# A gMLP, conv FFN and chunk attention trunk on 8 cores: where the gMLP phase asks for its norm rows, where ScalarE norms them, and where the spatial weights are loaded

## The chip, the cores and the metric

The kernel runs on the 8 cores of one Trainium2 chip. Each core takes two of the 16 sequences, 4096 rows of 1024 numbers, and the cores do not exchange anything. The metric is the device time of the slowest core in microseconds (us).

Engines: PE is TensorE (PEld is its weight load), DVE is VectorE, ACT is ScalarE, POOL is GpSimd, SP is SyncE, which only issues DMAs here.

## What is computed

```python
def rmsnorm(x, g):
    y = xf * lax.rsqrt(jnp.mean(xf * xf, axis=-1, keepdims=True) + EPS)
    return y * g

def gmlp_mixer(h, w_in, v_norm_g, w_s, b_s, w_out):   # layer 0, blocks of 128 rows
    z = jax.nn.gelu(h @ w_in)                          # 1024 -> 2048
    u, v = jnp.split(z, 2, axis=-1)
    v = rmsnorm(v, v_norm_g)
    w = jnp.where(mask[None], w_s, 0)                  # 8 groups of 128x128
    s = jnp.einsum('gij,bnjgc->bnigc', w, v) + b_s
    return (u * s) @ w_out

h = h + gmlp_mixer(rmsnorm(h, a_norm_g), ...)          # gMLP phase
h = h + conv_ffn(rmsnorm(h, f_norm_g[0]), ...)         # first conv FFN
k, v = split(rmsnorm(h, kv_norm_g) @ w_kv)
h = h + chunk_attention(rmsnorm(h, b_norm_g), k, v, ...)
h = h + conv_ffn(rmsnorm(h, f_norm_g[1]), ...)         # second conv FFN
return rmsnorm(h, final_norm_g)
```

The conv FFN is a gated MLP (1024 to 2 x 2816 and back) with a causal convolution of width 3. The change touches the first line of these four, the gMLP phase, alone.

## The kernel before

The program is written by hand, engine by engine: each of the five engines has its list of instructions, and semaphores tie them. Four phases follow each other: gMLP (class `PhaseA`), conv FFN, attention, conv FFN. Activations are bf16 in the matmuls, the residual stream is f32 in DRAM (`hin` at first, then `hmid`).

**The gMLP phase** works in 16 tiles t of 256 rows, that is two blocks b of 128 rows. The block number is m = 2t + b. Per tile PE does:

- T(t), `pe_pair`, L96: 16 transposes of the normed rows `xn`, two blocks;
- U(t), `pe_U`, L342: 64 matmuls of 256 columns, the gate part u, in two halves;
- V(t), `pe_V`, L353: 32 matmuls of 512 columns, the value part v, in two blocks;
- S(t), `pe_S`, L367: 16 spatial matmuls with the transposed spatial weights `wsT`;
- O(t), `pe_O`, L379: 32 output matmuls of 512 columns.

PE's order in the loop (`pe`, L309 to L322) is S(t), U(t+1), V(t+1), T(t+2), O(t). The transposes are thus two tiles ahead of the output. PSUM is a ring of four units of two banks; each use of a unit waits for the release of the use four before it (`Ring`, L220). The order in which `PhaseA.__init__` counts the uses is the order in which PE takes them.

**ACT** norms rows in pairs (`act_pair`, L204: two squares with a sum, L142, and two scales, L201, between which POOL computes the reciprocal root, L147 and L150). It does two gelus for U (`act_u`, L404) and, for each block of V, a gelu (`act_v`, L412) and a square (L142). In the loop (L391 to L398) the order is U gelus of t+1, norms of pair t+2, V gelus of t+1.

**DVE** copies the transposes to `hnT` with the gain (L102), norms the values (`dve_vn`, L463), adds the spatial bias (L471), multiplies by u (L478) and adds the residual (`dve_residual`, L487). Before its loop it also copies the transposed spatial weights (L425), zeroes their masked part (L427) and scales two small parameters (L118, L119).

**SP** asks for the norm rows (`sp_norm`, L183), for the residual rows (`sp_residual`, L188) and for the stores (`sp_store`, L191), in one list; what stands behind a wait is asked for after it. There are two buffers `hn` for norm rows and two `hr` for residual rows and results. `sp_norm(m)` waits until block m-2 has been scaled, `sp_residual(m)` until block m-2 has been stored, and the store of a block waits for its residual sum. In the loop (L544 to L551) the order is norm rows of tile t+2, residual rows of tile t, stores of tile t. The last two pairs of norm rows, 16 and 17, are `hmid` rows for the conv FFN.

**POOL** issues the weight loads, which cast f32 to bf16 on the way: the two halves of Wu (L494), the spatial weights `a_w_s` (L498), Wv (L502), Wo (L505, L506), and from tile 1 to tile 11 two pieces of the FFN's weights per tile (L822).

Of the kernel before, what the change touches and what calls it, by code (L numbers as in the profile page):

```python
# [242 lines left out]
class PhaseA:  # L243
# [4 lines left out]
    def __init__(self, core, rows, ring, w):  # L248
        self.core, self.rows, self.ring, self.w = core, rows, ring, w
        c = core  # L250
        self.Wu = c.at(ZONE_D, [8, 1024], BF16)
        self.Wv = c.at(ZONE_D + 16384, [8, 1024], BF16)
        self.Wo_a = c.at(ZONE_D + 32768, [6, 1024], BF16)
        self.v = [c.at(ZONE_G + 4096 * i, [1024], F32) for i in range(2)]
        self.prod = c.at(ZONE_G + 8192, [8, 256], BF16)
        self.wsT = c.at(ZONE_G + 12288, [8, 128], BF16)
        self.bsb = c.at(ZONE_G + 14336, [8, 128], F32)
        self.Wo_b = c.at(ZONE_G + 18432, [2, 1024], BF16)
        self.u = c.at(ZONE_G + 22528, [8, 256], F32)
        self.vn = [c.at(ZONE_G + 30720 + 2048 * i, [1024], BF16) for i in range(2)]  # L260
        self.hnT = c.at(rows.hnT_at, [8, 256], BF16)
        self.wsb = c.at(ZONE_W + 21 * 4096 + 2048, [8, 128], BF16)
        self.gvb = c.row_gain
        self.vnorm = Power(c, "a_vnorm")

        self.s_wu = c.sems("a_wu_in", 2)
        self.s_wv = c.sem("a_wv_in")
        self.s_wo = c.sem("a_wo_in")
        self.s_row = c.sem("a_row_params_in")
        self.s_ws = c.sem("a_ws_in")  # L270
        self.s_wsT_pe = c.sem("a_wsT_pe")
        self.s_wsT = c.sem("a_wsT")
        self.s_U = c.sem("a_U")
        self.s_u = c.sem("a_u")
        self.s_V = c.sem("a_V")
        self.s_v = c.sem("a_v")
        self.s_vn = c.sem("a_vn")
        self.s_S = c.sem("a_S")
        self.s_Sb = c.sem("a_S_bias")
        self.s_prod = c.sem("a_prod")  # L280
        self.s_O = c.sem("a_O")
        self.s_h = c.sem("a_h")
        ring.use(rows.s_hnT, 2, "T", 0)
        ring.use(self.s_wsT, 1, "wsT")
        self.count_uv(0)
        ring.use(rows.s_hnT, 4, "T", 1)
        for t in range(self.NTL):
            ring.use(self.s_prod, 2 * t + 1, "S", t, 0)
            ring.use(self.s_prod, 2 * t + 2, "S", t, 1)
            if t + 1 < self.NTL:  # L290
                self.count_uv(t + 1)
            ring.use(rows.s_hnT, 2 * (t + 2) + 2, "T", t + 2)
            ring.use(self.s_h, 2 * t + 1, "O", t, 0)
            ring.use(self.s_h, 2 * t + 2, "O", t, 1)
# [14 lines left out]
    def pe(self, e):  # L309
        e.wait_ge(self.core.s_ident, 3)  # L310
        self.rows.pe_pair(e, self.ring, 0)
        self.pe_wsT(e)
        self.pe_U(e, 0)
        self.pe_V(e, 0)
        self.rows.pe_pair(e, self.ring, 1)
        for t in range(self.NTL):
            self.pe_S(e, t)
            if t + 1 < self.NTL:
                self.pe_U(e, t + 1)
                self.pe_V(e, t + 1)  # L320
            self.rows.pe_pair(e, self.ring, t + 2)
            self.pe_O(e, t)  # L322
# [61 lines left out]
    def act(self, e):  # L384
        self.rows.act_pair(e, 0)
        self.act_u(e, 0, 0)
        self.act_u(e, 0, 1)
        self.rows.act_pair(e, 1)
        self.act_v(e, 0, 0)
        self.act_v(e, 0, 1)  # L390
        for t in range(self.NTL):  # L391
            if t + 1 < self.NTL:
                self.act_u(e, t + 1, 0)
                self.act_u(e, t + 1, 1)
            self.rows.act_pair(e, t + 2)
            if t + 1 < self.NTL:
                self.act_v(e, t + 1, 0)
                self.act_v(e, t + 1, 1)  # L398

# [19 lines left out]
    def dve(self, e, f0):  # L419
        c = self.core  # L420
        c.dve_ident(e)
        e.wait_ge(c.s_ga, 16)
        self.dve_hnT(e, 0)
        e.wait_ge(self.s_wsT_pe, 1)
        e.tensor_copy(out=self.wsT, in_=c.bank_bf(2 * self.ring.unit("wsT"))).then_inc(self.s_wsT, 1)  # L425
        e.wait_ge(self.s_wsT, 1)
        e.memset(self.wsT[64:128, :, 0:64], 0.0).then_inc(self.s_wsT, 1)  # L427
        c.dve_scale_params(e)
        e.wait_ge(self.s_row, 32)
        self.dve_vn(e, 0, 0)  # L430
        self.dve_hnT(e, 1)
        self.dve_vn(e, 0, 1)
        for t in range(self.NTL):
            self.dve_bias(e, t, 0)
            self.dve_bias(e, t, 1)
            self.dve_prod(e, t, 0)
            self.dve_prod(e, t, 1)
            if t + 1 < self.NTL:
                self.dve_vn(e, t + 1, 0)
            if t + 2 < self.NTL:  # L440
                self.dve_hnT(e, t + 2)
            elif t + 2 == self.NTL:
                f0.dve_halo(e, 0, (self.s_V, 2 * self.NTL))
                f0.dve_hnT(e, 0, 0, self.ring.unit("T", t + 2))
            else:
                f0.dve_hnT(e, 0, 1, self.ring.unit("T", t + 2))
            if t + 1 < self.NTL:
                self.dve_vn(e, t + 1, 1)
            self.dve_residual(e, t, 0)
            self.dve_residual(e, t, 1)  # L450
# [39 lines left out]
    def pool(self, e, f0):  # L490
        w = self.w
        self.core.pool_consts(e)
        for s in range(2):
            e.dma_start(out=self.Wu[:, :, s * 512:(s + 1) * 512],  # L494
                        in_=w["a_w_in"][:, s * 512:(s + 1) * 512].rearrange("(k p) n -> p k n", p=128)
                        ).then_inc(self.s_wu[s], 16)
            if s == 0:
                e.dma_start(out=self.wsb, in_=w["a_w_s"].rearrange("g i j -> i g j")).then_inc(self.s_ws, 16)  # L498
        self.rows.power.pool_power(e, 0)
        self.rows.power.pool_power(e, 1)  # L500
        for h in range(2):
            e.dma_start(out=self.Wv[:, 4 * h:4 * h + 4, :],  # L502
                        in_=w["a_w_in"][512 * h:512 * h + 512, 1024:2048].rearrange("(k p) n -> p k n", p=128)
                        ).then_inc(self.s_wv, 16)
        e.dma_start(out=self.Wo_a, in_=w["a_w_out"][0:768, :].rearrange("(k p) n -> p k n", p=128)).then_inc(self.s_wo, 16)  # L505
        e.dma_start(out=self.Wo_b, in_=w["a_w_out"][768:1024, :].rearrange("(k p) n -> p k n", p=128)).then_inc(self.s_wo, 16)  # L506
        self.rows.power.pool_power(e, 2)
# [26 lines left out]
    def sp(self, e):  # L534
# [6 lines left out]
                    in_=w["a_b_s"][0].partition_broadcast(128)).then_inc(self.s_row, 16)  # L541
        rows.sp_norm(e, 2)
        rows.sp_norm(e, 3)
        for t in range(self.NTL):  # L544
            rows.sp_norm(e, 2 * (t + 2))
            rows.sp_norm(e, 2 * (t + 2) + 1)
            rows.sp_residual(e, 2 * t)
            rows.sp_residual(e, 2 * t + 1)
            for b in range(2):
                e.wait_ge(self.s_h, 2 * t + b + 1)  # L550
                rows.sp_store(e, 2 * t + b)  # L551
# [967 lines left out]
```

## Time and profile before

| what | us |
|---|---|
| median of 3 runs | 3250.29 |
| the three runs | 3250.29, 3053.93, 3250.74 |
| the profiled execution | 3054.32 |
| its span, slowest core (core 4) | 3052.8 |
| spans of the 8 cores | 3027.7 to 3052.8 |
| PE busy in the span | 2922.2 (96%) |
| DVE, ACT, POOL busy | 1863.6, 1452.5, 704.2 |

Busy time counts an engine's instructions from start to end; a busy PE is not PE at its peak. The waits view names, for each line of an engine, what ended its idle time: total us, times, longest. A timeline row is start, duration, engine, line, then what it wrote and read, and in brackets the idle time before it. A DMA issue is short; its time to landing is listed apart. PEclk is the granted clock of TensorE, 1.00 being full speed.

### The profile page before, as it was taken

How to read it: one execution, taken by the hardware profiler on the slowest of the kernel's cores; microseconds unless marked ns; L12 is line 12 of the kernel's file. 1: busy time of each engine (PE TensorE's matmuls, PEld its weight loads, DVE VectorE, ACT ScalarE, POOL GpSimd, SP SyncE). 2: the span in 40 equal slices, each digit the busy share in tenths (PEclk: the TensorE clock that was granted, in tenths of full speed). 3: DMA queues.
4: the chain of work that ended last, by engine and by line, in shares of the span. 5: the costliest groups of instructions: out<-in, count | busy, mean ns of one | idle time of the engine just before them, and what ended most of it. 6: DMA issues, size and time to landing. Idle time of an engine off the chain costs nothing.

```text
span 3052.8 us, 63332 instructions; the slowest of 8 cores (3027.7 to 3052.8 us)
## 1 busy us (share of the span) xinstructions
PE 2922.2 (96%) x23453; PEld 2094.1 (69%) x23656; DVE 1863.6 (61%) x2725; ACT 1452.5 (48%) x2084; POOL 704.2 (23%) x1023
## 2 busy tenths in 40 slices
PE   4989989999999999999999999998999999999998
PEld 3555558678677687686666766666786776776875
DVE  1444447566566576574666676666675775765764
ACT  2344445345354354371555645555453553543643
POOL 1111114132132132141010100123232332322322
PEclk9999999999999999999999999999999999999999
DMA  8666646201101102184121222249412021021111
GB/s 158 142 148 164 175 147 132 77 31 61 70 29 70 70 23 76 70 153 104 70 82 59 71 88 81 83 83 196 91 70 71 14 84 70 15 84 44 41 56 42
DMA packets 119565, 258.84 MB, mean 85 GB/s; under 512 B 11488, under 2 KB 57824, under 8 KB 119136
## 3 DMA queue, kind: packets, MB, share of 16 engines
q1 hardware_dynamic: 57024, 205.23, 18.6%
q0 software_dynamic: 62240, 49.55, 12.0%
q8 instruction: 195, 3.19, 0.4%
q14 instruction: 106, 0.87, 0.1%
HBM read 237.19 MB, written 67.11 MB: 100 GB/s over the span
## 4 chain that ended last, share of the span: by engine, by line
PE 83%; DMA 6%; issue 4%; DVE 3%; ACT 3%; POOL 1%; SPq 0%; ACTq 0%; DVEq 0%; POOLq 0%
PE ps L668 39%; PE ps L682 19%; PE ps L1083 7%; PE ps L1075 7%; DMA big<-hin 4%; PE ps L1109 3%; PE ps L1143 2%; PE ps L96 2%; PE ps L379 2%; DMA big<-a_w_in 1%; PE ps L353 1%; PE ps L342 1%; ACT big L142 1%; DVE big L487 1%; ACT big L1202 1%
## 5 line engine op out<-in xcount | busy, mean ns | idle before, releaser
L668 PE MATMUL ps<-big 128*128 128x258 bf16 x11264 | 1243.2, 273 | 3.4 <-DVE big L779 3.4
L668 PEld LDWEIGHTS ps<-big 128*128 128x128 bf16 x11264 | 1093.1, 97 | 154.3 <-issue 6.0
L717 ACT ACTIVATE big<-ps,big 128x512 f32<-128x512 f32 x704 | 543.9, 774 | 670.7 <-PE ps L668 667.4
L839 POOL TENSOR_TENSOR big<-big 128x512 bf16<-128x512 f32 x352 | 449.3, 1277 | 1000.6 <-ACT big L724 1000.6
L682 PE MATMUL ps<-big 128*128 128x512 bf16 x2752 | 604.4, 379 | 3.4
L776 DVE SCALAR_TENSOR_TENSOR big<-ps,big 128x512 f32<-128x512 f32 x704 | 526.5, 748 | 128.6 <-ACT big L717 109.8
L779 DVE SCALAR_TENSOR_TENSOR big<-ps,big 128x512 f32<-128x512 f32 x704 | 528.3, 750 | 75.4 <-DVE big L776 2.8
L682 PEld LDWEIGHTS ps<-big 128*128 128x128 bf16 x2816 | 274.1, 98 | 322.2
L1202 ACT ACTIVATE big<-ps 128x512 bf16<-128x512 f32 (+2 forms) x368 | 289.0, 818 | 293.6 <-PE ps L1109 248.4
L142 ACT ACTIVATE big<-big 128x1024 bf16<-128x1024 f32 x192 | 201.9, 1052 | 341.3 <-DVE big L787 282.6
L787 DVE TENSOR_TENSOR big<-ps,big 128x1024 f32<-128x1024 f32 x64 | 78.4, 1224 | 454.0 <-PE ps L682 361.2
L1075 PE MATMUL ps<-big 128*128 128x256 bf16 x2048 | 246.6, 275 | 10.7 <-ACT big L1187 8.0
L147 POOL TENSOR_SCALAR big<-big 128x1 f32<-128x1 f32 x192 | 36.7, 191 | 928.3 <-ACT big L142 922.6
L1083 PE MATMUL ps<-big 128*128 128x512 bf16 x991 | 238.5, 379 | 3.8 <-DVE big L1271 1.3
L1075 PEld LDWEIGHTS ps<-big 128*128 128x128 bf16 x2048 | 200.6, 99 | 49.8 <-issue 13.4
L724 ACT ACTIVATE big<-big 128x512 f32<-128x512 f32 x352 | 218.1, 620 | 32.9 <-DVE big L779 32.9
L102 DVE TENSOR_TENSOR big<-ps,big 128x1024 bf16<-128x1024 bf16 x160 | 188.1, 1216 | 17.0 <-PE ps L96 16.6
L463 DVE SCALAR_TENSOR_TENSOR big<-big 128x1024 bf16<-128x1024 f32 x32 | 40.9, 1279 | 230.8 <-POOL big L150 230.8
L1083 PEld LDWEIGHTS ps<-big 128*128 128x128 bf16 x1024 | 97.8, 98 | 108.6 <-issue 2.8
L201 ACT ACTIVATE big<-big 128x1024 bf16<-128x1024 f32 x128 | 145.7, 1140 | 2.6 <-issue 0.5
L96 PE MATMUL ps<-big 128*128 128x128 bf16 x1280 | 95.0, 223 | 45.9 <-ACT big L201 44.3
L404 ACT ACTIVATE big<-ps 128x1024 f32<-128x1024 f32 x32 | 32.7, 1023 | 202.6 <-DVE big L478 133.5
(70 smaller groups left out, 1940.0 us busy)
## 6 DMA issues: line engine op xcount, KB each, us to landing
big<-hmid SPq DMA_DIRECT2D x192, 512.0 KB, 4.0
hmid<-big SPq DMA_DIRECT2D x96, 512.0 KB, 2.9
big<-hin SPq DMA_DIRECT2D x64, 512.0 KB, 7.8
big<-f_w_in POOLq DMA_DIRECT2D x43, 512.0 KB, 13.9
hout<-big SPq DMA_DIRECT2D x32, 512.0 KB, 2.8
big<-f_w_down POOLq DMA_DIRECT2D x22, 512.0 KB, 33.8
big<-a_w_in POOLq DMA_DIRECT2D x4, 1024.0 KB, 31.8
big<-w_kv POOLq DMA_DIRECT2D x4, 1024.0 KB, 13.0
```

The source lines that it names most:

```text
L102: return e.tensor_tensor(out=out, in0=self.bank_bf(bank), in1=gain.unsqueeze(2).to_broadcast([128, 8, 128]), op=ALU.mult)
L142: e.activation(out=junk, in_=src, func=AF.Square, accum_out=self.st[:, n % 4, 0:1]).then_inc(self.summed, 1)
L668: ins = e.matmul(out, lhsT=self.up_weight(j, half, k), rhs=self.hnT[:, k, blk * 256:blk * 256 + 258], start=(k == 0), stop=(k == 7))
L682: ins = e.matmul(self.core.bank(2 * u + half), lhsT=self.gated[:, k, b * 128:(b + 1) * 128], rhs=self.Wd[:, k, half * 512:(half + 1) * 512 ...
L717: e.activation(out=self.halves(acc), in_=self.shifted(t, j, half, 2), func=AF.Identity, scale=self.cw[:, f, 2:3], bias=self.cw[:, f, 3:4]) ...
L724: e.activation(out=acc, in_=acc, func=AF.Silu).then_inc(self.s_silu, 1)
L776: e.scalar_tensor_tensor(out=acc, in0=self.shifted(t, j, half, 1), scalar=self.cw[:, f, 1:2], in1=acc, op0=ALU.mult, op1=ALU.add).then_inc ...
L779: e.scalar_tensor_tensor(out=acc, in0=self.shifted(t, j, half, 0), scalar=self.cw[:, f, 0:1], in1=acc, op0=ALU.mult, op1=ALU.add).then_inc ...
L839: e.tensor_tensor(out=self.gated[:, j, :], in0=self.accG[n % 3], in1=self.accU[n % 3], op=ALU.mult).then_inc(self.s_prod, 1)
L1075: ins = e.matmul(self.core.bank(b)[:, prl * 256:(prl + 1) * 256], lhsT=W[:, k, pr * 128:(pr + 1) * 128], rhs=src[:, k, :], start=(k == 0), ...
L1083: ins = e.matmul(self.core.bank(b), lhsT=src[:, k, blk * 128:(blk + 1) * 128], rhs=W[:, k, half * 512:(half + 1) * 512], start=(k == 0), s ...
L1202: e.activation(out=self.PT[pair % 2][:, g * 1024 + a: g * 1024 + z], in_=self.core.ps[:, base + a: base + z], func=AF.Exp).then_inc(self.s ...
```

## The change

The whole diff:

```diff
--- before.py
+++ after.py
@@ -281,8 +281,8 @@
         self.s_O = c.sem("a_O")
         self.s_h = c.sem("a_h")
         ring.use(rows.s_hnT, 2, "T", 0)
+        self.count_uv(0)
         ring.use(self.s_wsT, 1, "wsT")
-        self.count_uv(0)
         ring.use(rows.s_hnT, 4, "T", 1)
         for t in range(self.NTL):
             ring.use(self.s_prod, 2 * t + 1, "S", t, 0)
@@ -309,9 +309,9 @@
     def pe(self, e):
         e.wait_ge(self.core.s_ident, 3)
         self.rows.pe_pair(e, self.ring, 0)
-        self.pe_wsT(e)
         self.pe_U(e, 0)
         self.pe_V(e, 0)
+        self.pe_wsT(e)
         self.rows.pe_pair(e, self.ring, 1)
         for t in range(self.NTL):
             self.pe_S(e, t)
@@ -389,11 +389,10 @@
         self.act_v(e, 0, 0)
         self.act_v(e, 0, 1)
         for t in range(self.NTL):
+            self.rows.act_pair(e, t + 2)
             if t + 1 < self.NTL:
                 self.act_u(e, t + 1, 0)
                 self.act_u(e, t + 1, 1)
-            self.rows.act_pair(e, t + 2)
-            if t + 1 < self.NTL:
                 self.act_v(e, t + 1, 0)
                 self.act_v(e, t + 1, 1)
 
@@ -421,11 +420,11 @@
         c.dve_ident(e)
         e.wait_ge(c.s_ga, 16)
         self.dve_hnT(e, 0)
+        c.dve_scale_params(e)
         e.wait_ge(self.s_wsT_pe, 1)
         e.tensor_copy(out=self.wsT, in_=c.bank_bf(2 * self.ring.unit("wsT"))).then_inc(self.s_wsT, 1)
         e.wait_ge(self.s_wsT, 1)
         e.memset(self.wsT[64:128, :, 0:64], 0.0).then_inc(self.s_wsT, 1)
-        c.dve_scale_params(e)
         e.wait_ge(self.s_row, 32)
         self.dve_vn(e, 0, 0)
         self.dve_hnT(e, 1)
@@ -494,14 +493,13 @@
             e.dma_start(out=self.Wu[:, :, s * 512:(s + 1) * 512],
                         in_=w["a_w_in"][:, s * 512:(s + 1) * 512].rearrange("(k p) n -> p k n", p=128)
                         ).then_inc(self.s_wu[s], 16)
-            if s == 0:
-                e.dma_start(out=self.wsb, in_=w["a_w_s"].rearrange("g i j -> i g j")).then_inc(self.s_ws, 16)
         self.rows.power.pool_power(e, 0)
         self.rows.power.pool_power(e, 1)
         for h in range(2):
             e.dma_start(out=self.Wv[:, 4 * h:4 * h + 4, :],
                         in_=w["a_w_in"][512 * h:512 * h + 512, 1024:2048].rearrange("(k p) n -> p k n", p=128)
                         ).then_inc(self.s_wv, 16)
+        e.dma_start(out=self.wsb, in_=w["a_w_s"].rearrange("g i j -> i g j")).then_inc(self.s_ws, 16)
         e.dma_start(out=self.Wo_a, in_=w["a_w_out"][0:768, :].rearrange("(k p) n -> p k n", p=128)).then_inc(self.s_wo, 16)
         e.dma_start(out=self.Wo_b, in_=w["a_w_out"][768:1024, :].rearrange("(k p) n -> p k n", p=128)).then_inc(self.s_wo, 16)
         self.rows.power.pool_power(e, 2)
@@ -541,11 +539,14 @@
                     in_=w["a_b_s"][0].partition_broadcast(128)).then_inc(self.s_row, 16)
         rows.sp_norm(e, 2)
         rows.sp_norm(e, 3)
-        for t in range(self.NTL):
-            rows.sp_norm(e, 2 * (t + 2))
-            rows.sp_norm(e, 2 * (t + 2) + 1)
+        rows.sp_norm(e, 4)
+        rows.sp_norm(e, 5)
+        for t in range(self.NTL):
             rows.sp_residual(e, 2 * t)
             rows.sp_residual(e, 2 * t + 1)
+            if t + 1 < self.NTL:
+                rows.sp_norm(e, 2 * (t + 3))
+                rows.sp_norm(e, 2 * (t + 3) + 1)
             for b in range(2):
                 e.wait_ge(self.s_h, 2 * t + b + 1)
                 rows.sp_store(e, 2 * t + b)
```

On **SP**, from behind the first parameters on (L183: norm rows, L188: residual rows, L191: stores of results). Before:

```order
L183 DMA big<-hin 128x1024 x4
L188 DMA big<-hin 128x1024 x2
L191 DMA hmid<-big 128x1024 x2
L183 DMA big<-hin 128x1024 x2
L188 DMA big<-hin 128x1024 x2
L191 DMA hmid<-big 128x1024 x2
L183 DMA big<-hin 128x1024 x2
```

and now:

```order
L183 DMA big<-hin 128x1024 x4
L188 DMA big<-hin 128x1024 x2
L183 DMA big<-hin 128x1024 x2
L191 DMA hmid<-big 128x1024 x2
L188 DMA big<-hin 128x1024 x2
L183 DMA big<-hin 128x1024 x2
L191 DMA hmid<-big 128x1024 x2
```

The norm rows of tile t+3 stand in front of the stores of tile t and behind its residual rows. Before, they stood behind these stores.

On **ACT**, from the second value block of tile 0 to the values of tile 1 (L404 and now L403: U gelus; L412 and now L411: V gelus; L142: squares of the values, and of norm rows; L201: scales of norm rows). Before:

```order
L412 ACTIVATE big<-ps 128x1024
L142 ACTIVATE big<-big 128x1024
L404 ACTIVATE big<-ps 128x1024 x2
L142 ACTIVATE big<-big 128x1024 x2
L201 ACTIVATE big<-big 128x1024 x2
L412 ACTIVATE big<-ps 128x1024
L142 ACTIVATE big<-big 128x1024
L412 ACTIVATE big<-ps 128x1024
L142 ACTIVATE big<-big 128x1024
```

and now:

```order
L411 ACTIVATE big<-ps 128x1024
L142 ACTIVATE big<-big 128x1024 x3
L201 ACTIVATE big<-big 128x1024 x2
L403 ACTIVATE big<-ps 128x1024 x2
L411 ACTIVATE big<-ps 128x1024
L142 ACTIVATE big<-big 128x1024
L411 ACTIVATE big<-ps 128x1024
L142 ACTIVATE big<-big 128x1024 x3
```

The two squares and two scales of the norm rows have moved ahead of the U gelus; the V gelus now follow these at once.

On **POOL**, the weight loads at the start. Before:

```order
L494 DMA big<-a_w_in 128x8x512
L498 DMA big<-a_w_s 128x8x128
L494 DMA big<-a_w_in 128x8x512
L147 TENSOR_SCALAR big<-big 128x1
L150 TENSOR_TENSOR big<-big 128x1
L147 TENSOR_SCALAR big<-big 128x1
L150 TENSOR_TENSOR big<-big 128x1
L502 DMA big<-a_w_in 128x4x1024 x2
L505 DMA big<-a_w_out 128x6x1024
L506 DMA big<-a_w_out 128x2x1024
```

and now (L493: Wu, L499: Wv, L503 and L504: Wo):

```order
L493 DMA big<-a_w_in 128x8x512 x2
L147 TENSOR_SCALAR big<-big 128x1
L150 TENSOR_TENSOR big<-big 128x1
L147 TENSOR_SCALAR big<-big 128x1
L150 TENSOR_TENSOR big<-big 128x1
L499 DMA big<-a_w_in 128x4x1024 x2
L502 DMA big<-a_w_s 128x8x128
L503 DMA big<-a_w_out 128x6x1024
L504 DMA big<-a_w_out 128x2x1024
```

`a_w_s` moved behind both halves of Wv.

On **PE**, the first tile. Before:

```order
L96 MATMUL ps<-big 128x128 x16
L328 MATMUL ps<-big 128x128 x8
L342 MATMUL ps<-big 128x256 x64
L353 MATMUL ps<-big 128x512 x32
L96 MATMUL ps<-big 128x128 x16
L367 MATMUL ps<-big 128x128 x16
```

and now:

```order
L96 MATMUL ps<-big 128x128 x16
L342 MATMUL ps<-big 128x256 x64
L353 MATMUL ps<-big 128x512 x32
L328 MATMUL ps<-big 128x128 x8
L96 MATMUL ps<-big 128x128 x16
L367 MATMUL ps<-big 128x128 x16
```

The 8 transposes of the spatial weights (L328) moved behind U(0) and V(0). DVE's copy and memset (L425, L427) keep their place ahead of the first normed values; only the two parameter scales now stand in front of them.

## Rows read from the trace of the kernel before

**Rows 1.** Spans and granted TensorE clock of cores 4 (the slowest) and 6.
```profile
core 4: 3052.8 us, clock 0.991
...
core 6: 3045.4 us, clock 0.991
```

**Rows 2.** Busy time by stretch, core 4; the first line names the columns.
```profile
core 4: us, PE busy (x) PEld busy (x) DVE busy (x) ACT busy (x) POOL busy (x), PEclk, DMA share, GB/s
63.72:443.72 380.00, 350.57 (x2371) 217.47 (x2402) 171.90 (x150) 159.16 (x210) 64.20 (x142) 0.97 0.58 147
63.72:87.96 24.24, 24.14 (x159) 15.35 (x162) 9.98 (x9) 10.54 (x14) 4.80 (x10) 0.93 0.02 3
398.54:421.13 22.59, 22.48 (x160) 14.30 (x160) 11.83 (x11) 10.42 (x14) 2.95 (x8) 1.00 0.38 140
443.72:466.35 22.63, 10.22 (x64) 5.81 (x64) 9.83 (x9) 4.48 (x6) 7.28 (x12) 0.77 0.78 189
```

**Rows 3.** Waits of PE, first 470 us: total, times, longest.
```profile
PE ps L96 <- ACT big L201: 44.3, 24, 11.9
PE ps L328 <- DMA big<-a_w_s: 19.4, 1, 19.4
PE ps L367 <- DVE big L463: 9.1, 8, 4.2
```

**Rows 4.** Waits of ACT, first 470 us: total, times, longest.
```profile
ACT big L142 <- DMA big<-hin: 39.4, 16, 4.8
ACT big L142 <- DMA big<-hmid: 14.0, 1, 14.0
```

**Rows 5.** Chain of waits, 196 to 223 us: start, us, what.
```profile
198.06 10.50 DMA big<-hin
```

**Rows 6.** Line L183, loads of norm rows, first 470 us.
```profile
DMA to landing us min/median/max: 3.4/10.1/16.7
```

**Rows 7.** Timeline, core 4: start, us, engine, line.
```profile
422.02 7.15 PE L342 MATMUL ps<-big 128*128 128x256 bf16 x64
...
447.54 2.34 DVE L478 TENSOR_TENSOR big<-ps,big 128x1024 bf16<-128x1024 f32 x2
...
459.20 7.32 PE L379 MATMUL ps<-big 128*128 128x512 bf16 x31 [0.22 <-issue]
```

**Rows 8.** DMA queues from 16 to 24 us: packets, MB, share.
```profile
q0 software_dynamic: 860, 0.30, 33.5%
```

**Rows 9.** Timeline, core 4, at the start.
```profile
32.33 0.69 DVE L425 COPY big<-ps 128x1024 bf16<-128x1024 bf16 x1 [19.15 <-PE ps L328]
33.26 0.48 DVE L427 MEMSET big<- 64x512 bf16 x1 [0.24 <-DVE big L425]
...
49.64 8.99 PE L353 MATMUL ps<-big 128*128 128x512 bf16 x31 [8.09 <-DMA big<-a_w_in]
```

**Rows 10.** Timeline of PE, core 6.
```profile
65.92 1.05 PE L367 MATMUL ps<-big 128*128 128x128 bf16 x16 [4.20 <-DVE big L463]
...
460.88 9.29 PE L668 MATMUL ps<-big 128*128 128x258 bf16 x83
```

**Rows 11.** Timeline of SyncE's DMA issues, core 4: start, us, line.
```profile
196.24 1.73 SPq L191 DMA_DIRECT2D hmid<-big  x2
...
205.73 1.98 SPq L188 DMA_DIRECT2D big<-hin  x2
...
399.13 1.46 SPq L191 DMA_DIRECT2D hmid<-big  x2
...
402.14 1.58 SPq L188 DMA_DIRECT2D big<-hin  x2
```

**Rows 12.** Line L188, loads of residual rows, first 470 us.
```profile
DMA to landing us min/median/max: 4.9/6.5/15.6
```

**Rows 13.** Page, part 5: squares (L142) and scales (L201) on ACT.
```profile
L142 ACT ACTIVATE big<-big 128x1024 bf16<-128x1024 f32 x192 | 201.9, 1052 | 341.3 <-DVE big L787 282.6
...
L201 ACT ACTIVATE big<-big 128x1024 bf16<-128x1024 f32 x128 | 145.7, 1140 | 2.6 <-issue 0.5
```

## The prediction

> **What bounds the kernel now.** I read the span first. The slowest core, core 4, took 3052.8 us and core 6 3045.4 [rows 1]. The profiled execution's own time is 3054.32 us, 1.5 us more than the span. The three timed runs were 3250.29, 3053.93 and 3250.74; the profile belongs to the level of the 3053.93, and my figure is for that level, not for the median of 3250.29. All differences below are made against 3054.32.
>
> Then I cut the gMLP phase by the starts of its spatial matmuls (L367). A tile with no stall takes 22.59 us: tile 12 [rows 2]. The 15 tiles from the start of S(0) to the start of S(15) took 380.00 us, though 15 x 22.59 is 338.85. After S(15) came another 22.63 us, of which PE worked 10.22, before the conv FFN began at 466.35 [rows 2]. The rest of that core, 3052.8 - 466.35 = 2586.5 us, is not touched by the change.
>
> The waits of PE say who is to blame. The transposes (L96) waited 44.3 us for ACT's scaled rows, the longest wait 11.9; the spatial matmuls waited 9.1 us for VectorE's normalized values, of which 4.2 belong to the first tile; before that PE stood 19.4 us for a_w_s [rows 3]. ACT in its turn waited 39.4 us for hin rows and 14.0 us for hmid rows [rows 4]. The chain of waits shows the same in a middle tile: rows asked for at 198.06, after the stores, landed 10.50 us later [rows 5]. PE is thus the bound, with gaps made by a load that SyncE asks for too late.
>
> **The middle tiles.** SyncE now asks for the norm rows of tile t+3 in turn t, ahead of the wait for that tile's results and of its stores; before, it asked after them. That is about one tile, 22 us, earlier, against a load that lands in 10.1 us (median) or 16.7 (worst) [rows 6]. ACT takes them ahead of the gelus, so the transposes have their rows while PE still does the output of the tile before. What is late next? The gap at L96 goes, and with it the 7 gaps of 0.7 us at L367 (9.1 less 4.2), since these are gelus of the value part that stood behind the norms on ACT. PE's own 22.59 us is then the bound. Nothing in work is added: ACT's two squares, two scales and four gelus are the same.
>
> Gain: 380.00 - 338.85 = 41.15 us. The first tile keeps its own loss: PE stands before S(0), the granted clock of the tile is 0.93, and it took 24.24 us with no wait in it [rows 2], 1.65 more than 22.59. This stays. Gain 39.5.
>
> **The last tile.** The hmid rows for the pair behind S(15) are now asked for a tile earlier too, so the wait of 11.9 us goes. What is late next is VectorE: the output matmuls O(15) need both products, and the two multiplications that began at 447.54 ended at 449.88, 6.16 us after S(15) began at 443.72 [rows 2, 7]. O(15) took 7.32 us in the trace, after a stand of the same kind. 6.2 + 7.3 = 13.5 us in place of 22.63: gain 9.1.
>
> **The start.** Three edits with one answer. (a) a_w_s leaves the front of the weight queue. Its packets are small: in the stretch where most of them went, 860 packets of q0 took 33.5% of 16 engines for 8 us, 0.050 us each [rows 8]. 1024 of them on 16 engines are 3.2 us that Wv no longer waits for, and Wv is what V(0) waits for, until 49.64 [rows 9]. The bounds: 0 us if hin rows, now asked for 4 us earlier because U(0) ends earlier, take the room; 8 us if a_w_s held up the queue for the whole of that stretch. I take 2.3, near the price of the packets less about 1 for these rows. (b) The transposes of a_w_s now follow V(0) on PE, 0.5 us, and VectorE's copy of them and the memset come ahead of the first normalized values: 0.1 + 0.69 + 0.24 + 0.48 us [rows 9], so 2.0 to 2.3 us from the end of V(0), where before VectorE began at once. I take 2.2 on the path to S(0), where PE waits for it. The bounds are 0.5 and 2.5. (c) The extra wait is that of PE for a_w_s: the transposes of tile 1, then S(0) stand behind it. a_w_s follows Wv in the same queue; at the pace of 860 packets in 8 us, it lands at the latest 9.5 us behind it, V(0) takes 9. Taken at 0, bounds 0 and 8. U(0) can begin earlier, when its first weights land, but V(0) waits for Wv anyway; that gives nothing. Sum of the start: -2.3 + 2.2 = about 0, from -7.5 to +10.
>
> **Sum.** 39.5 + 9.1 + 0 = 48.6 us. 3054.32 - 48.6 = 3005.7. Core 6 starts latest, S(0) at 65.92 and the FFN at 460.88 [rows 10]: its phase falls to 15 x 22.59 + 1.65 + 13.5 = 354.0, so its FFN starts at 419.9; with 3045.4 - 460.88 = 2584.5 behind it the span is 3004.4, with 1.5 around it 3005.9. Both cores say 3006, that is 1.6% below 3054.32.
>
> **What could break it: the residual rows.** SyncE now has, behind the stores of tile t-1, first the residual rows of tile t, which wait until these stores have landed, and then the norm rows. In a tile beside FFN weight loads (11 of them) the residual was asked for 9.5 us after the stores, at 205.73 after 196.24; in tile 12, without such loads, 3.0 us after (402.14 after 399.13) [rows 11]. It then lands in 6.5 us (median), 15.6 at worst [rows 12]. PE needs the first sum at the start of U, 422.02 - 399.13 = 22.9 us after the stores [rows 7, 11]; the sum takes about 1.2 us, as one of the two products of 2.34, so the rows must be there 21.7 us after the stores. Median: 9.5 + 6.5 = 16.0, in time by 5.7. That is why the main case prices it at 0. The tiles become shorter, the need does not come sooner than that, because it was taken from a tile of about 22.6.
>
> **Rivals.** *Late residuals, mild.* Stores that share the DMA engines with weight packets took 9.5 us in place of 3.0, that is 6.5 more; if the residual loads behind them meet the same packets, they too take 6.5 more. Then the rows are there at 9.5 + 6.5 + 6.5 = 22.5, 0.8 us late; in 11 tiles that is 9 us, 3015; at 2 us late 22 us, 3028. Against it: the weight loads are asked for before the stores, and DMA was busy 0.58 of the 380 us [rows 2], which in 340 us would be 0.65, and a load of 6.5 us (median) already stems mostly from tiles with weights. The Trainium skill (DMA: Bandwidth & Descriptors, section Queues, rings and completion order) has each DMA engine take packets from its queues in turn. By that rule the price of weight packets falls on every load that runs beside them, so the sum would be 3015 in place of 3006; the 9.5 against 3.0 agree with the rule, the median of 6.5 does not let it cost a second time.
> *Late residuals, hard: slower than before.* The worst landing in every such tile: 9.5 + 15.6 = 25.1, 3.4 late, and each such stand also costs what the lower clock cost tile 0, 1.65. 11 x 5.05 = 55.6 us, less 48.6, is +7: 3061. It decides from a lateness of 2.8 us in each of the 11 tiles. For it speaks only the maximum in [rows 12].
> *ACT held by its own rows.* The norm rows are asked for 2.0 us behind the residual, so they land 9.5 + 2.0 + 10.1 = 21.6 us after the stores (median), 28.2 at worst [rows 6, 11], and ACT has the gelus of U queued behind them. Two squares and two scales take 2 x 1.05 + 2 x 1.14 = 4.4 us [rows 13]. The first half of U is ready at 22.9 + 3.6 = 26.5. Median: done at 26.0, no loss. Worst: done at 32.6, two gelus of 1 us more make 34.6, where the first value gelu is due at 22.9 + 7.15 + 3.4 = 33.5: about 1 us a tile, 12 us in all, 3018.
> *a_w_s late at the start.* 8 us at S(0): 3014.
> *The stalls only move.* If DMA has no room for the earlier loads and half of the middle gain goes to new waits, 9.1 + 20 = 29 us are left: 3025; with none of it 3045. Against it: a whole tile of lead.
> *More at the start.* Wv 7.5 us earlier: 2998.
>
> **How the numbers follow.** Main case 0.62, own range 2998 to 3013; mild residuals or ACT held 0.20 (3013 to 3030); a_w_s late 0.06; stalls move 0.06; more at the start 0.04; hard residuals 0.02. A low end of 2994 takes in the whole start at its bound (48.6 + 7.5 is 56, 2998) and 0.1% of noise; the high end of 3036 leaves out the hard cases. Two per cent of 3054.32 is 61 us, about what a measurement of this kernel can tell from no change. The stalls that can go at all, 48.6, with the start's 7.5 do not reach it: faster 0.08. Slower by over 2% would need 110 us beyond my sum: 0.02. Within: 0.90.
>
> **What the profile after should show.** Tiles of 22.6 us from S(1) on, none above 23; no wait at L96 over 0.5 us; clock 1.00 in these tiles; the norm loads ahead of the stores on SyncE; after S(15) 13.5 us to the FFN, with the wait at the output matmuls put down to VectorE; S(0) within 3 us of 63.7 on core 4, VectorE's copy directly behind V(0). The FFN starts near 418 on core 4. I am wrong if U waits for the residual sums, if gaps at L96 stay, or if PE stands for a_w_s by more than 2 us behind V(0).

## The result

The changed kernel took 3006.67, 3005.30, 3191.17 and 3150.30 us, median 3078.49; the kernel before 3250.29, 3053.93, 3250.74 and 3050.72, median 3152.11. In the two long executions of the changed kernel the cores of one die ran at a granted clock of 0.93 to 0.95; such executions of either kernel are left out of the ratio, which is 0.9845, with a 95% interval of 0.9825 to 0.9864. The change makes the kernel 1.55% faster, less than 2%, but clear of noise. The profiled execution took 3006.67 us with a span of 3005.1; before it was 3054.32 and 3052.8 [rows 1].

The page of the profile after, its first line and part 4 (the chain that ended last):

```profile
span 3005.1 us, 63535 instructions; the slowest of 8 cores (2996.6 to 3005.1 us)
...
PE 95%; DMA 2%; ACT 1%; issue 1%; DVE 1%; POOL 0%; ACTq 0%; DVEq 0%; POOLq 0%; SPq 0%
PE ps L669 41%; PE ps L683 20%; PE ps L1084 7%; PE ps L1076 7%; PE ps L353 4%; PE ps L342 4%; PE ps L379 3%; PE ps L1110 3%; PE ps L1144 2%; PE ps L96 2%; DMA big<-a_w_in 1%; ACT big L1203 1%; PE ps L1116 1%; DMA big<-hin 1%; PE ps L367 0%
```

The chain is now 95% PE. The line numbers moved by one behind the edits: L668 is L669, L463 is L462, L487 is L486.

Waits of PE on the slowest core, now core 2, in the first 470 us (total us, times, longest):

```profile
PE ps L342 <- DMA big<-a_w_in: 12.7, 2, 8.4
PE ps L96 <- ACT big L201: 10.6, 2, 10.3
PE ps L353 <- DMA big<-a_w_in: 6.7, 1, 6.7
PE ps L367 <- DVE big L462: 5.7, 1, 5.7
PE ps L379 <- DVE big L477: 4.3, 1, 4.3
PE ps L669 <- DVE big L486: 3.8, 1, 3.8
```

Beside [rows 3]: L96 waited 44.3 us in 24 places and now 10.6 in two, which are the wait for the first normed rows at the start of the program. L367 has its one wait before S(0) left. The wait for a_w_s is gone. New are the waits of U(0) for its own weights (L342), of O(15) for the products (L379, 4.3 us) and of the FFN for a residual sum (L669, 3.8 us). ACT's waits in the same stretch:

```profile
ACT big L201 <- POOL big L150: 26.5, 15, 9.2
ACT big L142 <- DMA big<-hin: 5.8, 9, 1.5
```

It waited 39.4 us for hin rows before and 14.0 for hmid rows [rows 4]; now 5.8 and none. Busy time by stretch on core 2 (us, PE, PEld, DVE, ACT, POOL, clock, DMA share, GB/s): from S(0) to S(15), one tile beside weight loads, and from S(15) to the FFN:

```profile
60.70:402.30 341.60, 341.60 (x2400) 216.43 (x2401) 173.44 (x150) 161.56 (x211) 68.86 (x144) 0.99 0.72 169
199.02:221.61 22.59, 22.59 (x162) 14.33 (x161) 11.63 (x10) 10.74 (x15) 4.80 (x10) 1.00 0.85 186
402.30:416.79 14.49, 10.17 (x66) 5.27 (x64) 8.01 (x7) 0.26 (x1) 4.95 (x7) 0.88 0.93 184
```

The 15 tiles took 341.60 us where [rows 2] had 380.00; each of the 14 from S(1) on took 22.58 or 22.59 us, at clock 1.00, PE without a gap. DMA works 0.85 of a tile with weight loads. SyncE's issues in that tile, to be read against [rows 11]:

```profile
197.51 3.41 SPq L191 DMA_DIRECT2D hmid<-big  x2
207.34 1.35 SPq L188 DMA_DIRECT2D big<-hin  x2
208.78 1.83 SPq L183 DMA_DIRECT2D big<-hin  x2
```

Stores at 197.51, residual rows 9.8 us later when these had landed, norm rows right behind. The time from request to landing is 7.7 us (median) for norm rows, where [rows 6] had 10.1, and 18.5 at the longest, where it had 16.7; residual rows take 6.0 where [rows 12] had 6.5. The rows come in time because they are asked for a tile earlier; they travel at most 2.4 us faster in the median.

### The profile page after: what moved, and what is told of

Same layout as the page of the kernel before. It is cut to its first block, busy times and chain, and to the rows that moved or that the text cites. A ratio compares the mean times of both kernels' runs of the same rounds, so it can differ in the third digit from the quotient of the medians.

```text
span 3005.1 us, 63535 instructions; the slowest of 8 cores (2996.6 to 3005.1 us)
## 1 busy us (share of the span) xinstructions
PE 2927.6 (97%) x23656; PEld 2096.5 (70%) x23656; DVE 1866.2 (62%) x2725; ACT 1455.5 (48%) x2084; POOL 708.7 (24%) x1023
## 4 chain that ended last, share of the span: by engine, by line
PE 95%; DMA 2%; ACT 1%; issue 1%; DVE 1%; POOL 0%; ACTq 0%; DVEq 0%; POOLq 0%; SPq 0%
PE ps L669 41%; PE ps L683 20%; PE ps L1084 7%; PE ps L1076 7%; PE ps L353 4%; PE ps L342 4%; PE ps L379 3%; PE ps L1110 3%; PE ps L1144 2%; PE ps L96 2%; DMA big<-a_w_in 1%; ACT big L1203 1%; PE ps L1116 1%; DMA big<-hin 1%; PE ps L367 0%
## 5 line engine op out<-in xcount | busy, mean ns | idle before, releaser
L669 PE MATMUL ps<-big 128*128 128x258 bf16 x11264 | 1244.9, 273 | 3.9 <-DVE big L486 3.8
L669 PEld LDWEIGHTS ps<-big 128*128 128x128 bf16 x11264 | 1095.5, 97 | 154.0 <-issue 4.5
L683 PE MATMUL ps<-big 128*128 128x512 bf16 x2816 | 615.1, 379 | 0.0
L142 ACT ACTIVATE big<-big 128x1024 bf16<-128x1024 f32 x192 | 202.0, 1053 | 286.3 <-DVE big L788 275.3
L1076 PE MATMUL ps<-big 128*128 128x256 bf16 x2048 | 246.9, 275 | 10.5 <-ACT big L1188 8.1
L1084 PE MATMUL ps<-big 128*128 128x512 bf16 x1024 | 240.6, 379 | 1.2 <-DVE big L1272 1.1
L201 ACT ACTIVATE big<-big 128x1024 bf16<-128x1024 f32 x128 | 144.6, 1141 | 26.8 <-POOL big L150 26.5
L342 PE MATMUL ps<-big 128*128 128x256 bf16 x1024 | 121.3, 282 | 12.7 <-DMA big<-a_w_in 12.7
L462 DVE SCALAR_TENSOR_TENSOR big<-big 128x1024 bf16<-128x1024 f32 x32 | 41.0, 1282 | 139.7 <-POOL big L150 139.6
L1110 PE MATMUL ps<-big 128*128 128x512 bf16 x448 | 119.6, 379 | 5.9 <-ACT big L1203 3.1
```

What stands on the lines that cost most here:

```text
L342: ins = e.matmul(out, lhsT=self.Wu[:, k, f * 128:(f + 1) * 128], rhs=self.hnT[:, k, :], start=(k == 0), stop=(k == 7))
L669: ins = e.matmul(out, lhsT=self.up_weight(j, half, k), rhs=self.hnT[:, k, blk * 256:blk * 256 + 258], start=(k == 0), stop=(k == 7))
L683: ins = e.matmul(self.core.bank(2 * u + half), lhsT=self.gated[:, k, b * 128:(b + 1) * 128], rhs=self.Wd[:, k, half * 512:(half + 1) * 512 ...
L1076: ins = e.matmul(self.core.bank(b)[:, prl * 256:(prl + 1) * 256], lhsT=W[:, k, pr * 128:(pr + 1) * 128], rhs=src[:, k, :], start=(k == 0), ...
L1084: ins = e.matmul(self.core.bank(b), lhsT=src[:, k, blk * 128:(blk + 1) * 128], rhs=W[:, k, half * 512:(half + 1) * 512], start=(k == 0), s ...
L1110: ins = e.matmul(self.core.ps[:, base + place * 512: base + (place + 1) * 512], lhsT=K, rhs=Q, start=True, stop=True)
```

## The experiments

Eleven runs. The first four take the change apart, the others start from the changed kernel.

**Only SyncE's part.** Norm rows three tiles ahead, the rest as before:

```diff
+        rows.sp_norm(e, 4)
+        rows.sp_norm(e, 5)
         for t in range(self.NTL):
-            rows.sp_norm(e, 2 * (t + 2))
-            rows.sp_norm(e, 2 * (t + 2) + 1)
             rows.sp_residual(e, 2 * t)
             rows.sp_residual(e, 2 * t + 1)
+            if t + 1 < self.NTL:
+                rows.sp_norm(e, 2 * (t + 3))
+                rows.sp_norm(e, 2 * (t + 3) + 1)
```

> The kernel before with the SyncE part of the change alone: norm rows asked for three tiles ahead, ScalarE's order and the spatial weights as before. Theory (the lead of the rows is what pays): the waits of PE at L96 in the tiles go, tiles of 22.6 us, 13.5 us behind S(15); V gelus still stand behind the norms, but with rows in time that costs nothing, as in tiles 12 to 14 before. About 3006 to 3010 us, ratio 0.985. Rival (ScalarE's order is what pays, since V gelus and S wait behind the norms): 0.7 us gaps at L367 stay in 11 tiles and the last tile's wait goes, but L96 keeps part of its waits: 3025 to 3035, ratio 0.992.

Measured: ratio 0.9873, interval 0.9825 to 0.9921. Core 4, whose clock was 0.994, had a span of 3004.6 us. Its waits of PE, and its 15 tiles:

```profile
PE ps L96 <- ACT big L201: 10.6, 2, 10.4
...
PE ps L379 <- DVE big L478: 4.8, 1, 4.8
PE ps L367 <- DVE big L463: 4.2, 1, 4.2
```

```profile
61.67:402.11 340.44, 338.86 (x2370) 215.82 (x2401) 172.48 (x150) 161.20 (x216) 66.88 (x148) 0.99 0.70 168
```

340.44 us for 15 tiles, none but the first over 22.59: the theory holds, the rival falls. V gelus that still stand behind the norms on ACT cost nothing once the rows are there. The lead alone gives all of the middle gain. (Cores 0 and 1 of this execution had mean clocks of 0.984 and 0.985, 366.7 and 366.3 us for the 15 tiles and spans of 3030.8 and 3029.2; the six others lie between 2999.6 and 3008.4.)

**Only ScalarE's part.** The norms in front of the gelus, the rows asked for as before:

```diff
         for t in range(self.NTL):
+            self.rows.act_pair(e, t + 2)
             if t + 1 < self.NTL:
                 self.act_u(e, t + 1, 0)
                 self.act_u(e, t + 1, 1)
-            self.rows.act_pair(e, t + 2)
-            if t + 1 < self.NTL:
                 self.act_v(e, t + 1, 0)
```

> The kernel before with ScalarE's part alone: norms in front of the gelus, rows still asked for behind the stores. Theory (the lead pays): rows land some 10 us into a tile and now hold up the U gelus too; the transposes come no earlier, the V gelus and S later: tiles some 1 to 2 us longer than before in the 11 tiles with weight loads, 3055 to 3080, ratio 1.00 to 1.01. Rival (ScalarE's order pays): the gaps at L367 go, 7 x 0.7 us, and part of those at L96: 3035 to 3045, ratio 0.995.

Measured: ratio 1.0057, interval 1.0038 to 1.0075: slower by 0.6%, clear of noise. Core 4 in total (us, times, longest):

```profile
ACT big L142 <- DMA big<-hin: 217.2, 21, 19.1
...
PE ps L96 <- ACT big L403: 39.3, 10, 6.3
```

and in one tile (start, us, engine, line):

```profile
122.15 1.61 SPq L183 DMA_DIRECT2D big<-hin  x2
...
133.47 1.06 ACT L142 ACTIVATE big<-big 128x1024 bf16<-128x1024 f32 x1 [18.79 <-DMA big<-hin]
...
138.92 1.92 ACT L403 ACTIVATE big<-ps 128x1024 f32<-128x1024 f32 x2
...
140.18 1.86 PE L96 MATMUL ps<-big 128*128 128x128 bf16 x16 [5.06 <-ACT big L403]
```

The rows were asked for at 122.15 and ACT stood 18.79 us for them, with two finished halves of U waiting for their gelus behind it. The transposes then waited 5.06 us, and not for their rows but for PSUM: their ring unit is released by a U gelus (L403). From S(0) to S(15) this core took 404.46 us, 24 more than before. This half of the change is a loss by itself; it is harmless only because SyncE's half makes the rows early.

**Only the spatial weights' part.** a_w_s loaded behind Wv, transposed behind V(0), copied on VectorE behind the parameter scales:

```diff
-        self.pe_wsT(e)
         self.pe_U(e, 0)
         self.pe_V(e, 0)
+        self.pe_wsT(e)
...
-            if s == 0:
-                e.dma_start(out=self.wsb, in_=w["a_w_s"].rearrange("g i j -> i g j")).then_inc(self.s_ws, 16)
...
                         ).then_inc(self.s_wv, 16)
+        e.dma_start(out=self.wsb, in_=w["a_w_s"].rearrange("g i j -> i g j")).then_inc(self.s_ws, 16)
```

> The kernel before with the spatial weights' part alone (load behind Wv, transposes behind V(0), the copy on VectorE). Theory: V(0) starts 4 to 5 us earlier, VectorE's copy gives 2.2 back, S(0) of the slowest core some 3 us earlier: 3048 to 3052, ratio 0.999. Rival (the loads at the start are only exchanged, V(0) gains nothing): ratio 1.000 to 1.001.

Measured: ratio 0.9999, interval 0.9987 to 1.0011. V(0) started between 42.7 and 45.6 us on the eight cores, before between 45.5 and 50.9; S(0) of the latest core at 61.3 in place of 65.9. So the part does what it says, and the rival's "V(0) gains nothing" falls. The time itself decides nothing: the interval holds both the theory's ratio of 0.999 and the rival's 1.000. Core 4's waits of PE in the tiles:

```profile
PE ps L96 <- ACT big L201: 42.8, 24, 10.3
...
PE ps L367 <- DVE big L463: 10.9, 9, 5.7
```

The late rows are still there, 42.8 us at L96, and its 15 tiles from 58.9 took 379.4. The latest core reached the FFN at 466.18, against 467.0 before. On the average of the eight cores S(0) came 2.9 us earlier, but the 15 tiles took 381.0 us where they had taken 374.3: tiles with late rows took up more than the start had saved. Why they became longer is not shown, and it is one execution each.

**Without the spatial weights' part** (SyncE's and ScalarE's parts together, the diffs above):

> The changed kernel without the spatial weights' part. Theory: tiles of 22.6 us, the tail as in the changed kernel, the start as before: 3006 plus 3 = 3009, ratio 0.986. Rival (the earlier start is what brought the phase to 22.6 us tiles, since SyncE's and PE's lead differ): more than 3015, with waits left at L96 or L342.

Measured: ratio 0.9871, interval 0.9824 to 0.9918; spans 2996.9 to 3005.0, S(0) at 60.6 to 65.1 us, 15 tiles in 340.2 to 340.5 us. The rival falls. Beside the 0.9873 of SyncE's part alone, ScalarE's part adds nothing that these runs resolve. The theory's 3 us for the spatial weights' part are not resolved either: the slowest span is 3005.0 here and 3005.1 in the changed kernel, where S(0) is at 58.5 to 60.7 and so earlier, but the time from the FFN on is up to 2588.6 us, here up to 2585.8. The next run looks at one cause of that.

**The new wait at the end.** In the changed kernel the FFN began at 416.79 and then stood. The chain of waits of core 2 (start, us, what), and two rows of the timeline:

```profile
402.57 1.24 DVE big L486
...
403.87 11.29 DMA hmid<-big
...
415.22 9.30 DMA big<-hin
...
424.68 1.24 DVE big L486
...
426.05 4.03 PE ps L669 x18
```

```profile
401.49 5.77 POOL L831 DMA_DIRECT2D big<-f_w_down  x8 [0.23 <-issue]
...
408.57 8.38 PE L379 MATMUL ps<-big 128*128 128x512 bf16 x32 [4.32 <-DVE big L477]
```

The down weights of the FFN, 8 loads of 512 KB from 401.49 on, meet the stores of tile 14 (11.29 us to landing) and then the last residual rows (9.30 us); the sum of the last block came at 424.68, and PE stood 3.82 us, then ran at clock 0.50. In the kernel before, POOL asked for the down weights only behind the norm roots of the late pair. By then the last residual rows, asked for from 447.33 on and there 8.2 us after their requests at most, were landing (core 4):

```profile
447.33 2.15 SPq L188 DMA_DIRECT2D big<-hin  x2
...
456.83 5.81 POOL L830 DMA_DIRECT2D big<-f_w_down  x8 [0.24 <-issue]
```

The earlier norm rows thus also brought these loads forward, from 13.1 us behind S(15) to 0.8 us ahead of it. The next run holds them until the residual rows are in:

```diff
         e.wait_ge(self.s_U, 2 * self.NTL)
+        for b in range(2):
+            e.wait_ge(self.rows.s_hr[b], 16 * self.NTL)
         for q in range(0, 4):
             f0.pool_wd(e, q)
```

> The changed kernel, with the loads of the FFN's down weights (L831) held until the residual rows of tile 15 have landed. Theory (those loads stand in front of these rows on the DMA engines, so VectorE's residual sums and the FFN's second unit wait): PE's wait for L486, 3.8 us on core 2 and 0.4 to 2.7 on the others, goes, with the low clock behind it; 3 to 5 us off the slowest core: 3002, ratio 0.983. Rival (the rows are late by themselves, since they wait for the stores of tile 14): the wait stays within 1 us, ratio 0.9845; should the held weights come too late, PE waits at the down matmuls and the time rises.

Measured: spans of 2996.6 to 2999.4 us in the profiled execution; another of its executions had 3002.3 at the slowest. There is no ratio of this run. The same kernel again:

> The changed kernel with the down weights held, run beside the two others and the kernel before. Expected: spans as in its first look, none above 3000 us; ratio to the kernel before 0.982 to 0.983, where the changed kernel had 0.9845. Rival (the first look was lucky): ratio 0.984 to 0.985.

Measured: ratio 0.9841, interval 0.9817 to 0.9866; spans of 2997.7 to 3001.3, against 2996.6 to 3005.1 in the changed kernel. PE of core 5 in the first of the two runs, O(15) and then the FFN:

```profile
407.75 9.88 PE L379 MATMUL ps<-big 128*128 128x512 bf16 x32 [4.32 <-DVE big L477]
417.46 22.71 PE L671 MATMUL ps<-big 128*128 128x258 bf16 x205
```

The wait for the residual sum (L669 in the changed kernel, L671 here) is gone on all eight cores in both runs. The last residual rows landed 3.8 to 6.8 us after their requests in the first run, where the changed kernel had 8.8 to 15.6. That the down weights made these rows late is shown. What it is worth is less clear. The time from the FFN's start to the end is 2580.5 to 2584.5 us, where the changed kernel has 2580.6 to 2588.6. But the kernel before had up to 2586.5 without this wait, and a kernel below that also holds the loads has up to 2588.5 without it, so these rests differ by some us for a cause that stays open. The ratios do not resolve the gain: 0.9841 lies in the range of my rival (0.984 to 0.985) and outside the expected 0.982 to 0.983, and the span bound of 3000 was missed by 1.3 us.

**The start.** Is it bound by what stands in front of Wv? Two broadcast loads of 512 KB were moved back:

```diff
-        e.dma_start(out=self.gvb, in_=w["a_v_norm_g"].partition_broadcast(128)).then_inc(self.s_row, 16)
-        e.dma_start(out=self.bsb.rearrange("p a b -> p (a b)"),
-                    in_=w["a_b_s"][0].partition_broadcast(128)).then_inc(self.s_row, 16)
         rows.sp_norm(e, 2)
         rows.sp_norm(e, 3)
         rows.sp_norm(e, 4)
         rows.sp_norm(e, 5)
+        e.dma_start(out=self.gvb, in_=w["a_v_norm_g"].partition_broadcast(128)).then_inc(self.s_row, 16)
+        e.dma_start(out=self.bsb.rearrange("p a b -> p (a b)"),
+                    in_=w["a_b_s"][0].partition_broadcast(128)).then_inc(self.s_row, 16)
```

> The changed kernel, with the two broadcast loads of 512 KB for value gain and spatial bias asked for behind the norm rows of tile 2 in place of ahead of those of tile 1. Theory (the start is bound by the DMA engines' time, so what is taken from in front of Wv brings V(0) forward): V(0) starts about 3 us earlier, near 41, and S(0) too: ratio 0.9835. Rival (these loads are needed by VectorE's first normalized values, about 54, and now land after that): S(0) no earlier or later by some us: ratio 0.985 to 0.987.

Measured: ratio 0.9837, interval 0.9766 to 0.9908. V(0) started at 39.6 to 41.3 us, 3 us earlier, as the theory had it; but VectorE of core 4 (timeline) did this:

```profile
50.61 0.48 DVE L427 MEMSET big<- 64x512 bf16 x1 [0.24 <-DVE big L425]
61.05 1.28 DVE L462 SCALAR_TENSOR_TENSOR big<-big 128x1024 bf16<-128x1024 f32 x1 [9.95 <-DMA big<-a_b_s]
```

The first normalized values waited 9.95 us for a_b_s, S(0) came at 63.8 to 67.8 us, later than in the changed kernel, and the slowest span rose to 3010.4. The rival holds by the spans, the theory for V(0); the ratio's wide interval holds both figures.

> Both of the two edits before together. Theory: they touch different ends of the phase and add up, some 6 to 8 us under the changed kernel: 2999, ratio 0.982. Rival: no better than the better one of the two.

Measured: ratio 0.9844, interval 0.9791 to 0.9897; spans 3002.6 to 3010.5. By the spans the two do not add up: the late loads cost more than the hold gives. The ratio resolves nothing here. This is the kernel with a rest of up to 2588.5 us from the FFN's start, though no core waits for the residual sum.

The third edit is VectorE's order at the start:

```diff
         c.dve_scale_params(e)
+        e.wait_ge(self.s_row, 32)
+        self.dve_vn(e, 0, 0)
         e.wait_ge(self.s_wsT_pe, 1)
...
-        e.wait_ge(self.s_row, 32)
-        self.dve_vn(e, 0, 0)
-        self.dve_hnT(e, 1)
         self.dve_vn(e, 0, 1)
+        self.dve_hnT(e, 1)
```

> Both edits, and on VectorE the first normalized values ahead of the copy of the spatial weights, the second ahead of the transposes' copy. Theory (the 2.2 us that the copy costs on the way to S(0) is VectorE's order, not its work): V(0) end to S(0) falls from 7.1 us to about 5.2, and S(0) and U(1) start up to 1.9 us earlier than in the kernel with both edits: ratio 0.9815. Rival (U(1) then waits for the transposes' copy, which now stands last): S(0) earlier, U(1) no earlier, same time as with both edits.

Measured: ratio 0.9830, interval 0.9771 to 0.9889; spans 3003.7 to 3007.7. With the late loads still in it, this run cannot tell the order's worth: S(0) waits for them. So the next one leaves the loads in place:

> The changed kernel with the down weights held and VectorE's order at the start changed as above, all loads in their old order. Theory: V(0) end to S(0) 5.2 us in place of 7.0, U(1) behind the transposes' copy, so U(1) some 1 us earlier than with the hold alone: spans 2997 to 2999 us. Rival: U(1) waits for the copy as long as S(0) gained; spans as with the hold alone, 2997 to 2999.5.

Measured: ratio 0.9815, interval 0.9802 to 0.9828; spans 2994.4 to 2997.1. From the end of V(0) to S(0) it is 5.1 us in place of 7.0, on all cores. U(1) starts 7.3 to 7.4 us behind V(0)'s end in place of 8.7, 1.3 us earlier, as the theory had it. From V(0)'s end to the FFN's start the eight cores take 361.2 to 362.6 us, with the hold alone (first run) 363.1 to 364.5. The span ranges of theory and rival overlap, and the measured spans lie at the low end of both or below; it is the start of U(1) that tells them apart.

The last run also asks for the spatial bias alone behind the norm rows of tile 2, with a semaphore of its own:

> The changed kernel with the down weights held, VectorE's order at the start changed (first normalized values, copy of the spatial weights, second normalized values, transposes' copy), and of the two broadcast loads only the spatial bias asked for behind the norm rows of tile 2. Theory (512 KB less in front of Wv brings V(0) 1.5 us forward, and the bias is needed only behind S(0)): S(0) 1.5 us earlier than with the bias in its old place: spans near 2995 us, ratio 0.981. Rival (the bias lands too late, as both loads did at 61): VectorE's bias addition waits, V(1) behind it by the PSUM ring, and the span is that of the kernel with the old place or some us more.

Measured: spans 2990.3 to 2995.1, the lowest of all; single times from 2996.66 on. Its ratio, 0.9845 with 0.9809 to 0.9880, is wide, with two runs of 3024 us in it, and does not resolve the step. Core 1, the slowest (timeline of PE: V(0), S(0), U(1)):

```profile
43.47 9.86 PE L354 MATMUL ps<-big 128*128 128x512 bf16 x32 [7.15 <-DMA big<-a_w_in]
...
58.40 1.05 PE L368 MATMUL ps<-big 128*128 128x128 bf16 x16 [3.73 <-DVE big L464]
60.66 3.57 PE L343 MATMUL ps<-big 128*128 128x256 bf16 x16 [1.21 <-DVE big L102]
```

V(0) starts at 38.8 to 44.1 us, on average 41.8, where the same kernel with the bias in its old place has 43.9; S(0) at 53.8 to 58.4. The 512 KB were worth 2 us to V(0), and the bias came in time. By the slowest spans this version is 58 us under the kernel before, and 10 under the changed one; the narrowest ratio is that of the version before it, 0.9815.

## Why the forecast was right in part

**The figure.** I forecast 3006 for the level of the 3053.93, and two of the four executions of the changed kernel took 3006.67 and 3005.30. The other two took 3191.17 and 3150.30, and the median of all four, 3078.49, lies outside the range of 2994 to 3036. The step that failed is the choice in my first paragraph: "my figure is for that level, not for the median of 3250.29". Two of the three times shown were of the other level, and yet it got no term in the sum and no chance among the rivals. The relative change of 1.6% that I gave is inside the measured interval of 1.36% to 1.75%, and below 2%, as my chance of 0.90 said.

**The terms, on core 4.** It fell from 3052.8 to 2999.6 us, by 53.2:

| term | forecast | measured | how |
|---|---|---|---|
| the start, S(0) | 0 | -4.6 | 63.7 to 59.1 |
| 15 tiles | -39.5 | -38.9 | 380.0 to 341.1 |
| S(15) to the FFN | -9.1 | -6.7 | 22.6 to 15.9 |
| the rest | 0 | -3.0 | 2586.5 to 2583.5 |

**The middle was right in its main step, the lead of the rows, and in size.** L96's waits and the 0.7 us gaps at L367 went, the tiles are 22.59 us. But I put the gaps at L367 down to ScalarE's order; SyncE's part alone removes them as well, so they too were late rows. And "ACT takes them ahead of the gelus" was told as a help: alone it costs 0.6%, and on top of SyncE's part it gains nothing that the runs resolve.

**The last tile was mis-sized.** The products held O(15) back as forecast (6.27 us from S(15) on core 2, forecast 6.2). O(15) itself took 8.4 us there and 9.8 on core 4 in place of 7.3. Core 2 by stretch (columns as in [rows 2]), and O(15) on core 4:

```profile
408.00:410.00 2.00, 1.43 (x4) 0.59 (x5) 2.00 (x3) 0.00 (x0) 0.00 (x0) 0.50 0.93 128
410.00:412.00 2.00, 2.00 (x8) 0.75 (x6) 0.58 (x1) 0.00 (x0) 0.00 (x0) 0.68 1.07 261
```

```profile
406.43 9.79 PE L379 MATMUL ps<-big 128*128 128x512 bf16 x32 [4.32 <-DVE big L477]
```

The granted clock was 0.50 (1.2 GHz) when O(15) began, after PE had stood 4.3 us. Before, on core 4, the two blocks of transposes ran in front of O(15) at the low clock, and the clock was up after its first matmuls.

**The step "is not touched by the change" was wrong.** I took the rest of the program, from the FFN on, as it was. And the step "what is late next is VectorE" stopped one short: behind the products the residual rows of tile 15 are late, by 0.4 to 3.8 us on the eight cores. The change itself brought this about, since it let POOL ask for the down weights 13.9 us earlier, measured from S(15), and so ahead of these rows. I had the lateness of residual rows as a rival, but for the middle tiles, where it did not come: no tile waited for L486, with 9.8 us to the stores' landing and DMA busy 0.85. The Trainium skill (DMA: Bandwidth & Descriptors, section Queues, rings and completion order), which I weighed there, has each DMA engine serve its queues in turn. The trace agrees at the end of the phase: beside 8 weight loads a store took 11.29 us to land and the residual rows 9.30, and with the loads held the wait was gone.

**The start was mis-sized.** The rows at the start, core 2 after (timeline):

```profile
43.92 9.78 PE L353 MATMUL ps<-big 128*128 128x512 bf16 x32 [6.70 <-DMA big<-a_w_in]
...
53.54 0.61 PE L328 MATMUL ps<-big 128*128 128x128 bf16 x8
...
54.26 0.69 DVE L425 COPY big<-ps 128x1024 bf16<-128x1024 bf16 x1 [36.21 <-PE ps L328]
...
60.70 1.87 PE L367 MATMUL ps<-big 128*128 128x128 bf16 x16 [5.66 <-DVE big L462]
```

VectorE's copy stands right behind the transposes; from the end of V(0) to S(0) it is 7.0 us where it was 5.1, 1.9 given back where I took 2.2. But V(0) starts at 42.1 to 44.1 us in place of 45.5 to 50.9: 6.2 us earlier on core 4, 5.0 on the average of the cores, where I took 2.3 and had bounds of 0 and 8. The price of 0.050 us a packet was too low. Why each cost more than its own time was not tried. S(0) on core 4 moved by 4.6 us, where I had called it within 3. PE did not wait for a_w_s: it landed 5 us behind Wv, V(0) takes 9.

**That the slowest core came out on the figure** was partly luck, since terms cancel: 4.6 us more at the start, 2.4 less at the end (both on core 4), and the new wait in the FFN's first tile with the low clock behind it. On core 2, the slowest, the rest took 2588.3 us, up from 2581.2; 3.8 of these 7.1 us are the wait.

## What to carry to other kernels

When a load is late, look at what its request stands behind in the issuing engine's list, and move the request; how the consumer orders its work matters only once the data is in time, and putting work that waits for a load in front of work that is ready turns a hidden wait into a shown one (0.9873 for the first edit alone, 1.0057 for the second alone). When a long gap closes at the end of a phase, follow the next two or three things that come behind it on every engine, above all weight loads of the next phase: their requests move forward too, and can come to stand in front of small loads. Loads at a program's start can be put behind the one that everything waits for, if each still lands before its first use: moved too far back they cost more than they gave.

## What the runs showed of the hardware

A DMA share of 0.85 in tiles of 22.59 us left every load in time: busy DMA engines were no bound by themselves. Beside eight weight loads of 512 KB the last residual loads took 8.8 to 15.6 us to land, and 3.8 to 6.8 with these loads held. After a stand of 4.3 us TensorE's granted clock was 0.50 for the start of O(15), and the same 32 matmuls took 8.4 us on one core and 9.8 on another, against 7.07 in the tiles at clock 1.00; so the same stand cost these two cores different amounts. With the 1024 packets of 256 bytes of a_w_s out of the way V(0) started at 43.4 us on the average of the eight cores in place of 48.4, 5 us for 3.2 us of packet time by my count.
